# Convolutional layer: first pair projected by chunk, its taps in two sums, one gate projection moved behind mean and squares

### What is the reference?

```python
def _conformer_conv(h, w_in, b_in, conv_w, conv_b, ln_g, ln_b, w_out):
    proj = h @ w_in + b_in                      # 1024 -> 3 x 1024
    a, b, gate = jnp.split(proj, 3, axis=-1)
    u = a * jax.nn.sigmoid(b)
    u = lax.conv_general_dilated(               # depthwise, causal, 31 taps
        u, conv_w[:, None, :].astype(u.dtype), window_strides=(1,),
        padding=[(B_CONV - 1, 0)], dimension_numbers=('NWC', 'WIO', 'NWC'),
        feature_group_count=B_WIDTH) + conv_b
    u = jax.nn.silu(_layer_norm(u, ln_g, ln_b))
    return (u * jax.nn.silu(gate)) @ w_out
```

### What does the change do?

Products 0 and 1 (b and a of pair 0) are done by chunk: `first_products` fills the bank of product 0 with b and a of chunk 0, then that of product 1 with b and a of chunk 1. DVE gates each chunk when its bank is full (`first_gate`), and takes the taps of pair 0 in another order (`first_taps`): 16 taps of chunk 0 alone, in two sums (`b.conv` of the chunk and, as a spare, that of chunk 7), which are then added; the gate of chunk 1; eight steps with one tap of each chunk; the gate of pair 1; and the last 16 taps of chunk 1 alone, in two sums again. The gate product of pair 3 (product 11) leaves `b_order`: its first four matmuls are issued between "sum" and "squares", its other twelve after "squares", and ACT takes its silu in the loop over units, at n == 3. `b.hT` gets a buffer of its own, and `b.squares` now lies in `b.padded`. Granule 0 of the layer is held until product 1 is done.

```diff
 NEXT_GATE = 25
+LEAD = 16
 def b_order():
     order = []
-    for i in range(len(B_PRODUCTS)):
+    for i in range(len(B_PRODUCTS) - 1):
         order.append(("product", i))
         if i % 2 == 1 and 3 <= i < 10:
             order.append(("taps", i // 2 - 1))
     return order
+LAST_PRODUCT = ("b", "product", len(B_PRODUCTS) - 1)
...
     banks.plan(("b", "sum"), Banks.LONG)
     banks.plan(("b", "squares"), Banks.LONG)
+    banks.plan(LAST_PRODUCT)
     out("b")
...
             for i, (kind, pair) in enumerate(B_PRODUCTS):
-                whole(w["b_w_in"][0], D * kind + 2 * P * pair, 2 * P, (layer, "product", i), plain=True)
+                whole(w["b_w_in"][0], D * kind + 2 * P * pair, 2 * P, (layer, "product", max(i, 1)), plain=True)
             out(layer, w["b_w_out"][0])
...
-    b.squares = k.carve(KC, SEQ)
-
-    b.hT = b.squares
+    b.hT = k.carve(KC, SEQ)
...
+def b_begin(k, pe, i):
+    k.wait_landed(pe, k.first_granule["b"] + i)
+    k.take(pe, ("b", "product", i))
+def b_product(k, pe, b, i, half, chunks):
+    return b_chunk(k, pe, b, i, half, k.bank(("b", "product", i))[:, SEQ * half:SEQ * (half + 1)], chunks)
+def b_chunk(k, pe, b, i, half, out, chunks):
+    w = k.raw[:, (k.first_granule["b"] + i) % RAW, :].rearrange("p (c n) -> p c n", c=KC)
+    for c in chunks:
+        wait_normed(k, pe, c // 2 + 1)
+        last = pe.matmul(out, w[:, c, P * half:P * (half + 1)], b.hT[:, c, :], start=(c == 0), stop=(c == KC - 1))
+    return last
+def first_products(k, pe, b):
+    for half in range(2):
+        name = ("b", "product", half)
+        k.take(pe, name)
+        for i in range(2):
+            if half == 0:
+                k.wait_landed(pe, k.first_granule["b"] + i)
+            last = b_chunk(k, pe, b, i, half, k.bank(name)[:, SEQ * i:SEQ * (i + 1)], range(KC))
+        k.fill(last, name)
 def b_tensor(k, pe):
     b = b_buffers(k)
     for kind, i in b_order():
         name = ("b", kind, i)
         if kind == "product":
-            g = k.first_granule["b"] + i
-            k.wait_landed(pe, g)
-            k.take(pe, name)
-            w = k.raw[:, g % RAW, :].rearrange("p (c n) -> p c n", c=KC)
-            for half in range(2):
-                for c in range(KC):
-                    wait_normed(k, pe, c // 2 + 1)
-                    last = pe.matmul(k.bank(name)[:, SEQ * half:SEQ * (half + 1)], w[:, c, P * half:P * (half + 1)], b.hT[:, c, :],
-                                     start=(c == 0), stop=(c == KC - 1))
+            if i == 0:
+                first_products(k, pe, b)
+            if i < 2:
+                continue
+            b_begin(k, pe, i)
+            b_product(k, pe, b, i, 0, range(KC))
+            last = b_product(k, pe, b, i, 1, range(KC))
         else:
             pe.wait_ge(k.b_diagonals, i + 1)
             pe.wait_ge(k.b_pair_done, i + 1)
...
                                      b.padded[:, 2 * i + half, tap:tap + SEQ], start=(tap == 0), stop=(tap == TENSOR_TAPS - 1))
         k.fill(last, name)
-    for name, what, ready in (("sum", b.conv, k.conv_ready), ("squares", b.squares, k.b_squares_ready)):
-        k.take(pe, ("b", name))
-        for c in range(KC):
-            pe.wait_ge(ready, c + 1)
-            last = pe.matmul(k.bank(("b", name))[:, 0:SEQ], k.mean, what[:, c, :], start=(c == 0), stop=(c == KC - 1))
-        k.fill(last, ("b", name))
+    k.take(pe, ("b", "sum"))
+    for c in range(KC):
+        pe.wait_ge(k.conv_ready, c + 1)
+        last = pe.matmul(k.bank(("b", "sum"))[:, 0:SEQ], k.mean, b.conv[:, c, :], start=(c == 0), stop=(c == KC - 1))
+    k.fill(last, ("b", "sum"))
+    i = LAST_PRODUCT[2]
+    b_begin(k, pe, i)
+    b_product(k, pe, b, i, 0, range(4))
+    k.take(pe, ("b", "squares"))
+    for c in range(KC):
+        pe.wait_ge(k.b_squares_ready, c + 1)
+        last = pe.matmul(k.bank(("b", "squares"))[:, 0:SEQ], k.mean, b.squares[:, c, :], start=(c == 0), stop=(c == KC - 1))
+    k.fill(last, ("b", "squares"))
+    b_product(k, pe, b, i, 0, range(4, KC))
+    k.fill(b_product(k, pe, b, i, 1, range(KC)), LAST_PRODUCT)
     out_tensor(k, pe, "b", (k.b_high_ready, k.b_mixed))
...
 def b_scalar(k, act):
     b = b_buffers(k)
-    for i, (kind, pair) in enumerate(B_PRODUCTS):
-        if kind == 0:
-            continue
+    def gate_product(i):
+        kind, pair = B_PRODUCTS[i]
         name = ("b", "product", i)
-        ahead(k, act, name)
         k.wait_filled(act, name)
         if kind == 1 and pair >= 2:
...
             dst = b.gate_in[:, pair % 2, cols] if kind == 1 else b.gate[:, c, :]
             last = act.activation(dst, k.bank(name)[:, cols], ACT.Sigmoid if kind == 1 else ACT.Silu, bias=k.column("b_b_in", c, kind))
         k.release(last, name)
+    for half in range(2):
+        ahead(k, act, ("b", "product", half))
+        k.wait_filled(act, ("b", "product", half))
+        act.activation(b.gate_in[:, 0, SEQ * half:SEQ * (half + 1)], k.bank(("b", "product", half))[:, 0:SEQ], ACT.Sigmoid,
+                       bias=k.column("b_b_in", half, 1)).then_inc(k.b_first_gate, 1)
+    for i in range(2, len(B_PRODUCTS) - 1):
+        if B_PRODUCTS[i][0] != 0:
+            ahead(k, act, ("b", "product", i))
+            gate_product(i)
...
+        if n == 3:
+            gate_product(LAST_PRODUCT[2])
...
+    def first_gate(half):
+        name, cols = ("b", "product", half), slice(SEQ * half, SEQ * (half + 1))
+        k.wait_filled(v, name)
+        v.wait_ge(k.b_first_gate, half + 1)
+        k.release(v.scalar_tensor_tensor(b.padded[:, half, pad:], k.bank(name)[:, SEQ:2 * SEQ], k.column("b_b_in", half, 0),
+                                         b.gate_in[:, 0, cols], ALU.add, ALU.mult), name)
+        k.wait_released(v, name)
+        if half == 1:
+            v.sem_inc(k.b_pair_done, 1)
     def gate(pair):
...
         k.wait_released(v, a_name)
         v.sem_inc(k.b_pair_done, 1)
-    def taps(pair):
-
-        for tap in range(TENSOR_TAPS, CONV_TAPS):
-            if tap == NEXT_GATE and pair < 3:
-
-                gate(pair + 1)
+    def tap_of(c, tap, out, begin):
+        window, weight = b.padded[:, c, tap:tap + SEQ], k.column("b_conv_w", c, tap)
+        if begin and tap == TENSOR_TAPS:
+            last = v.tensor_scalar(out, window, weight, k.column("b_conv_b", c), ALU.mult, ALU.add)
+        elif begin:
+            last = v.tensor_scalar(out, window, weight, None, ALU.mult)
+        else:
+            last = v.scalar_tensor_tensor(out, window, weight, out, ALU.mult, ALU.add)
+        last.then_inc(steps.sem, 1)
+        steps.done += 1
+    def two_sums(c, first, beyond, spare):
+        for tap in range(first, beyond):
+            if tap > first + 1 or first > TENSOR_TAPS:
+                v.wait_ge(steps.sem, steps.done - 1)
+            odd = (tap - first) % 2 == 1
+            tap_of(c, tap, spare if odd else b.conv[:, c, :], tap == TENSOR_TAPS or tap == first + 1)
+        v.wait_ge(steps.sem, steps.done)
+        steps.link(v.tensor_tensor(b.conv[:, c, :], b.conv[:, c, :], spare, ALU.add))
+    def first_taps():
+        first_gate(0)
+        two_sums(0, TENSOR_TAPS, TENSOR_TAPS + LEAD, b.conv[:, KC - 1, :])
+        first_gate(1)
+        for tap in range(TENSOR_TAPS, CONV_TAPS - LEAD):
             for half in range(2):
-                c = 2 * pair + half
-                window, weight = b.padded[:, c, tap:tap + SEQ], k.column("b_conv_w", c, tap)
                 if tap > TENSOR_TAPS:
                     v.wait_ge(steps.sem, steps.done - 1)
-                if tap == TENSOR_TAPS:
-                    last = v.tensor_scalar(b.conv[:, c, :], window, weight, k.column("b_conv_b", c), ALU.mult, ALU.add)
-                else:
-                    last = v.scalar_tensor_tensor(b.conv[:, c, :], window, weight, b.conv[:, c, :], ALU.mult, ALU.add)
-                last.then_inc(steps.sem, 1)
-                steps.done += 1
+                tap_of(half, tap + LEAD * (1 - half), b.conv[:, half, :], half == 1 and tap == TENSOR_TAPS)
+        gate(1)
+        v.wait_ge(steps.sem, steps.done)
+        two_sums(1, CONV_TAPS - LEAD, CONV_TAPS, b.conv[:, KC - 2, :])
+    def taps(pair):
+        if pair == 0:
+            first_taps()
+        else:
+            for tap in range(TENSOR_TAPS, CONV_TAPS):
+                if tap == NEXT_GATE and pair < 3:
+                    gate(pair + 1)
+                for half in range(2):
+                    if tap > TENSOR_TAPS:
+                        v.wait_ge(steps.sem, steps.done - 1)
+                    tap_of(2 * pair + half, tap, b.conv[:, 2 * pair + half, :], tap == TENSOR_TAPS)
...
-    gate(0)
     for pair in range(4):
```

More of the change, by code:

```diff
@@ L829, in __init__ @@
         self.b_squares_ready = sem("b_squares_ready")
+        self.b_first_gate = sem("b_first_gate")
         self.b_root_ready = sem("b_root_ready")
```

1 line of the change is left out of this document (added).

### What did one profiled run look like?

The page is one execution under the profiler, slowest core; times in us unless marked ns, Lnnn a source line. Parts: engine busy times, 40 slices in busy tenths (PEclk is TensorE's granted clock), DMA queues, the critical chain, the costliest instruction groups (busy, mean ns, idle before and its releaser), DMA issues.

```text
span 2000.3 us, 25942 instructions
## 1 busy us (share of the span) xinstructions
PE 1927.1 (96%) x9260; PEld 1609.3 (80%) x9260; DVE 1533.2 (77%) x1806; ACT 1231.4 (62%) x1411; POOL 186.5 (9%) x241
## 2 busy tenths in 40 slices
PE   8989989899989899999989999999999999999998
PEld 6868877688778788888878888888888888888887
DVE  7765976868667554546878888888888888888887
ACT  5562135755654444344857777777777777777775
POOL 4013401314011000000020000000000000000000
PEclk9999999899989999999999999999999999999999
DMA  9423234324324255554369999999999999999995
GB/s 346 148 85 106 89 132 143 126 100 170 131 77 177 85 210 190 189 189 148 158 223 380 376 374 381 369 387 366 378 387 372 382 354 400 371 375 382 368 389 218
DMA packets 73946, 511.59 MB, mean 256 GB/s; under 512 B 9088, under 2 KB 9088, under 8 KB 13952
## 3 DMA queue, kind: packets, MB, share of 16 engines
q1 hardware_dynamic: 70736, 498.87, 65.8%
q0 software_dynamic: 3120, 11.54, 2.0%
HBM read 503.03 MB, written 7.34 MB: 255 GB/s over the span
## 4 chain that ended last, share of the span: by engine, by line
PE 84%; DVE 8%; ACT 4%; issue 2%; POOL 1%; DMA 0%; SPq 0%; DVEq 0%; ACTq 0%; POOLq 0%
PE psum L1039 15%; PE psum L1041 15%; PE psum L1040 15%; PE psum L1048 10%; PE psum L1442 5%; PE psum L1456 5%; PE psum L1449 5%; PE psum L2021 4%; DVE low L1002 3%; ACT high L999 2%; PE psum L2029 1%; PE psum L3607 1%; PE psum L1482 1%; PE psum L1487 1%; ACT h L1757 1%
## 5 line engine op out<-in xcount | busy, mean ns | idle before, releaser
L1002 DVE TENSOR_TENSOR low<-raw,high 128x2048 fp32r<-128x2048 f32 x459 | 1046.4, 2286 | 276.7 <-ACT high L999 273.0
L999 ACT ACTIVATE high<-raw 128x2048 fp32r<-128x2048 f32 x459 | 876.4, 1911 | 353.1 <-PE psum L1041 182.6
L1039 PE MATMUL psum<-high,yT_high 128*128 128x512 f32 x1344 | 531.3, 395 | 1.8 <-issue 1.7
L1041 PE MATMUL psum<-high,yT_low 128*128 128x512 f32 x1344 | 524.1, 390 | 0.0
L1040 PE MATMUL psum<-low,yT_high 128*128 128x512 f32 x1344 | 523.0, 389 | 0.0
L1039 PEld LDWEIGHTS psum<-high,yT_high 128*128 128x128 f32 x1344 | 252.4, 188 | 54.0 <-issue 2.0
L1041 PEld LDWEIGHTS psum<-high,yT_low 128*128 128x128 f32 x1344 | 252.2, 188 | 53.8
L1040 PEld LDWEIGHTS psum<-low,yT_high 128*128 128x128 f32 x1344 | 252.7, 188 | 49.5
L1442 PE MATMUL psum<-high,hT_high 128*128 128x512 f32 (+2 forms) x464 | 124.5, 389 | 0.7 <-issue 0.5
L1449 PE MATMUL psum<-low,hT_high 128*128 128x512 f32 (+2 forms) x464 | 122.5, 385 | 0.1
L1456 PE MATMUL psum<-high,hT_low 128*128 128x512 f32 (+2 forms) x464 | 122.0, 385 | 0.0
(11 more groups left out here) (405 smaller groups left out, 2097.8 us busy)
## 6 DMA issues: line engine op xcount, KB each, us to landing
raw<-in_moe_weights SPq DMA_DIRECT2D x336, 1024.0 KB, 5.6
raw<-in_weights SPq DMA_DIRECT2D x132, 1024.0 KB, 4.9
raw<-in_weights SPq DMA_DIRECT2D x2, 896.0 KB, 4.6
raw<-in_weights SPq DMA_DIRECT2D x2, 768.0 KB, 8.1
x<-in_x SPq DMA_DIRECT2D x2, 512.0 KB, 4.1
raw<-in_weights SPq DMA_DIRECT2D x2, 512.0 KB, 4.2
base<-x POOLq DMA_DIRECT2D x1, 1024.0 KB, 6.5
rows<-arena POOLq DMA_DIRECT2D x1, 1024.0 KB, 5.1
```

The lines of the kernel that those rows point to most:

```text
L999: eng.activation(high, raw, ACT.Copy).then_inc(k.high_ready, 1)
L1002: eng.tensor_tensor(low, raw, high.bitcast(F32), ALU.subtract).then_inc(k.low_ready, 1)
L1039: pe.matmul(out, lhs.high, rhs.high, start=start, stop=False)
L1041: return pe.matmul(out, lhs.low, rhs.high, start=False, stop=stop)
```

### What were the times without the change?

| | before |
|---|---|
| median of 3 runs | 1999.14 us (1999.12 to 1999.91) |
| the profiled execution's own time | 2002.15 us |
| its span, first to last instruction | 2000.3 us |
| PE busy | 1927.1 us (96%) |
| DVE busy | 1533.2 us (77%) |
| ACT busy | 1231.4 us (62%) |
| POOL busy | 186.5 us (9%) |
| mean granted clock of TensorE | 0.987 |

### Did it help?

The edit hardly moved the run time (+0.14%).

| | before | changed |
|---|---|---|
| median | 1999.38 us (1997.79 to 2001.75, 20 runs) | 2002.44 us (2000.77 to 2003.59, 20 runs) |
| profiled execution, span | 2000.3 us | 2001.1 us |

The ratio is 1.0014, with a 95% interval from 1.0007 to 1.0020: the change makes the kernel 2.8 us slower (1.4 to 4.0; the two medians lie 3.1 apart). That is within 0.2%, and clear of zero. The forecast of +1.6 us had the right sign; it is 1.2 us short at the middle, and lies inside the interval. The changed median of 2002.44 us lies in the stated range of 1997.8 to 2002.9, near its upper end.

What follows compares the result with a forecast made beforehand. Layer b was taken as bound by PE, with DVE 1.0 us behind. Terms 0 (lead), +1.5 (clock) and +0.1 (ACT) gave +1.6 us on 2002.15, carried to the median as 2000.7 us; range 1997.8 to 2002.9.

Steps and rivals of the forecast that it cites:

- What bounds the layer: Layer b up to the sum: PE bounds, DVE has 1.0 us of slack; further PE savings become a wait for DVE.
- DVE's end held by product 8, transfer, ACT, split: Before pair 3's taps: product 8 frees a slot, then load, ACT's upper part and DVE's third split at 254.85 follow unchanged.
- The lead: DVE's start in pair 0, 7 us sooner, is spent waiting 5.8 us at pair 1's gate; term 0.
- POOL: POOL's second set of diagonals beside taps: up to 4 us longer, wanted by PE only at 215.
- ACT and the silus of product 11: Silu of 0.84 us in the loop of units, mostly hidden in ACT's 0.83 us wait: +0.1 us.
- The rival in which ACT pays in full: Loop of units: silus not hidden, 0.84 us and another 1.0 of waiting, so 2001.7 us; chance 0.08.
- SP's queue: Loads waiting for product 11 start at 289.6 instead of 274.7, still with 11 us of cover: 0.
- The clock: PE's 5.9 us idle inside the sum halves its clock; squares end at 284.4 against 282.91: +1.5 us.
- the clock's return: After PE comes back at 276.3, full clock returns 4.1 to 4.8 us later, at 280.4 to 281.1.
- the term at full clock: Sum to end of squares with no half clock: squares end at 282.35 against 282.91, -0.6 us.
- The milder reading of the rows: PE's gap inside the sum leaves the clock unharmed: -0.6 us; as a rival 1998.6 us, chance 0.11.
- the sign turn: Clock low through the squares: decides the sign if full clock returns later than about 285 us; rival's chance 0.05.

Runs made afterwards that it cites:

- e6: Kernel before with only DVE's third split of output weights moved to tap 25 of pair 3; ratio 0.9998 (0.9989 to 1.0008).
- e5: Changed kernel with DVE's third split of output weights moved from ahead of pair 3's taps to tap 25; ratio 0.9976 (0.9964 to 0.9987).
- e1: Changed kernel with product 11 moved back ahead of the sum, keeping products 0 and 1 by chunk and the new tap order; ratio 1.0005 (0.9996 to 1.0014).
- e9: Kernel before with only the gate product of pair 3 moved and the third split at tap 25 of pair 3; ratio 0.9980 (0.9971 to 0.9989).
- e10: Changed kernel with twelve matmuls of no use put into PE's gap inside the sum; ratio 1.0000 (0.9991 to 1.0009).
- e2: Kernel before with only the gate product of pair 3 moved, first products and taps of pair 0 as before; ratio 1.0012 (1.0003 to 1.0021).
- e3: Changed kernel with the four matmuls between sum and squares put behind the squares; ratio 1.0017 (1.0008 to 1.0026).
- e4: Changed kernel with twelve matmuls of product 11 put into the sum's gap and the last four behind the squares; ratio 0.9999 (0.9990 to 1.0008).
- e8: As e7, with two instead of four matmuls of product 11 between sum and squares; ratio 0.9971 (0.9959 to 0.9982).
- e7: Changed kernel with pair 1's gate later, PE's taps of pair 0 added during pair 1, and splits spread over pair 3; ratio 0.9972 (0.9959 to 0.9984).
- e11: Changed kernel with the third split behind the subtraction of the mean and two matmuls between sum and squares; ratio 0.9972 (0.9961 to 0.9983).

### Why was the prediction right, and where it was short?

**What bounds the layer: shown.** That PE's saving ahead of the sum turns into a wait for DVE beyond 1.0 us was the base of everything. The sum now waits 5.98 us for DVE, forecast 5.9. e6 shows the other side: with PE's work left in place, a DVE that is 6 us early brings 0.0 us in B - A.

**DVE's end held by product 8, transfer, ACT, split: shown.** The chain names these four in their order, and DVE's last addition moved by 0.1 us. e5 takes the hold away and 4.0 us come out of B - A.

**The lead is worth nothing: shown.** Forecast were a wait of 5.8 us and pair 1 later by 0.9; measured 5.26 and 0.7. e1 (0.0) and e9 (0.7 better without it) confirm the term 0. The estimate for the additions of two sums was a little too dear.

**POOL: within its bounds.** Its second set took 9.83 us instead of 8.24 and was ready at 183.7, far ahead of its use at 215.

**ACT and the silus of product 11: forecast +0.1, measured 0.0.** They run from 293.69 to 294.50, and the silu of unit 4 starts at 294.61, 2.01 us after that of unit 3 (292.60), the same 2.01 as between the other units. The rival in which ACT pays in full has fallen. The profile was needed for that: read by its words, 0.84 and 1.0 in place of the 0.1, this rival gives 2002.5 and not 2001.7, and so the measured time.

**SP's queue: 0, as forecast.** The slowest load took 10.3 us, and no engine waited for it.

**The clock: right in kind; its size holds in one profile and not in the other.** The fall came, and e10 shows that it is the whole loss. The squares ended at 285.49 where 284.4 was forecast, outside the 283 to 285 that were to show the forecast right, and inside the 286 that would have shown it wrong. In B - A that is +2.5 where +1.5 was forecast, 1.0 us short, and it falls into two terms.

The first is the clock's return. The forecast let it come 4.1 us after PE was back, the lower of the two values read from the trace before, so that only part of the four matmuls ran at half clock. In the changed kernel's profile it took 282.0 - 276.5 = 5.5 us: both chunks and all four matmuls ran at half clock, and the clock's price was 2.7 us (e10 against the changed kernel) where 2.1 was forecast. With the upper value, 4.8 us, the sum would have given about +1.8, still short: two readings were too few for a bound. In e2, with the same gap, the return took 4.3 us and the price was 2.1 us (24.02 against e10's 21.92), as forecast. How long the low clock lasts behind PE's return is thus not fixed, and whether the term was short in the mean of all runs stays open: the whole times, +2.8 (1.4 to 4.0) and +2.4, have room for both.

The second is the term at full clock, -0.6 forecast and -0.3 measured in e10. It was 0.3 us too good, by the start of the four matmuls and by the length of the squares, as said at e10.

The fall itself, taken from the longest idle time in the rows and from the rule weighed beside it, was the right side to take. After each of the three idle times of 6.0 us (changed, e2, e3) the clock was at half; with 2.22 us (e5) it stayed at 1.00, which fits a price that is paid for the length of the idle time. By itself it does not show it, since idle times of 2.4 us elsewhere did both. The milder reading of the rows, -0.6, is what e10 comes near to once the gap is filled (-0.3).

One aside of the forecast does not come out of its own sum. It has the sign turn where the clock returns at about 285 us. From -0.6, with half of each microsecond at half clock lost, the sign turns some 1.2 us after PE's return; at 285 the loss reaches 3.8 us, about 0.2% of the whole time.

### What carries over to other kernels?

Work taken off an engine that bounds is worth only the slack of the next one; find that slack first (here 1.0 us of 6.9), and follow the late engine's last wait backwards to what really holds it, here a weight split that waited for a slot. If TensorE has to wait for several microseconds, put work that is needed into the wait, not in front of the next link of the chain: the gap costs nothing, the half clock behind it does. A step that is ready but not urgent (a split, a gate) belongs where its engine is idle anyway; the moved gate product and a moved split brought the 6 us that the restructured first pair did not.

### What did the runs show of the hardware?

The low clock lasted 6.8 us in the changed kernel (275.1 to 282.0) and in e2 (272.5 to 279.3), and 10.2 us in e3 (275.2 to 285.4), in all three with an idle time of 6.0 us. e3 has 1.05 us of idle time soon after PE's return, the other two have none; with one profile of it this is an observation and not a rule. In e4 the same 1.05 us at full clock left the clock at 1.00.

The low clock at the start of layer b is not the change's. In the changed kernel's windows above it is 0.96 in 165 to 166 and 0.83 in 169 to 170, and products 0 to 3 took 29.55 us instead of 27.86. The profile of e6, whose first part is that of the kernel before, has the same (0.74 in 163 to 164 us). In the profile of the kernel before the fall came 30 us sooner, at 133.9. Where an idle time is as short as 2.4 us, one execution falls there and another does not, so a comparison of two single profiles has to allow for up to 1.7 us at such a place.

When taps with two inputs in SBUF run beside POOL's diagonals, time is lost, and which of the two engines loses it is not fixed. In the changed kernel DVE took 5.92 us for 14 taps (its timeline above), and POOL:

```profile
173.85 9.83 POOL L2009 TENSOR_SCALAR h<-const 128x128 f32<-128x128 f32 x14
```

and in e8, which is the same up to there:

```profile
173.14 8.34 POOL L2009 TENSOR_SCALAR h<-const 128x128 f32<-128x128 f32 x14
```

```profile
175.70 7.39 DVE L2187 SCALAR_TENSOR_TENSOR arena<-arena,const 128x256 f32<-128x256 f32 x14
```

POOL took 9.83 us and DVE 5.92 in the one, 8.34 and 7.39 in the other, where 8.22 and 5.63 are the times alone. The Trainium skill, GPSIMD Engine Reference, section "Key points", says that GpSimd shares its interfaces to SBUF with VectorE and that it contends with instructions that have two inputs there; the rows agree, with 1.9 us lost in the sum of both engines in either case. Four further profiles (e1, e5, e7, e11) look like the first, with 9.82 to 10.15 us on POOL and 5.93 to 6.22 on DVE, so that the division in e8 is the rarer of the two.
